# Attention biases added by VectorE in the pass that takes the maximum

## The diff under test

The scores are computed negated and divided by the slope (the gain of q carries the factor). One VectorE instruction reads the bank, adds a table of distances from SBUF, multiplies by the slope, writes the sum to SBUF and takes the row minimum; ScalarE's exp with scale -1 then reads SBUF. In FOX one matmul for each head spreads the gate sums over 128 rows, and ScalarE copies them to SBUF as that head's table; the causal matmul stays. The compressed scores get one more VectorE product. DIFF's sub-norm is cut into four events in slots of their own. At the start the loads from the second weight block on wait until x has landed.

```diff
+            put(TT * h - 2, "FB", h)
...
-            put(last, "SUB", i)
-            put(last + (5 if i < TT - 1 else 1), "SUN", i)
+            put(last, "SUQ", i)
+            put(last + (1 if i < TT - 1 else 0), "SUB", i)
+            put(last + (3 if i < TT - 1 else 1), "SUG", i)
+            put(last + (6 if i < TT - 1 else 1), "SUN", i)
             if i < TT - 1:
-                put(last + 7, "OT", i)
+                put(last + 8, "OT", i)
...
+        def bias_of(m, u):
+            kind, h, c, i = u
+            s0, n = span(u)
+            if m == FOX:
+                return fb[:, h % 2, 0:n], 1.0
+            c0 = 384 - P * i + s0
+            return (distW if kind == "win" else distD)[:, c0:c0 + n], SLOPES8[h if m == NSA else 2 * h + 1]
+        def scores_at(m, j, n):
+            return prob_f[j % TT][:, 0:n] if m == FOX else prob[:, j % 4, 0:n]
...  SyncE
             sp.dma_start(par[:, :], params).then_inc(par_in, 16)
+            sp.wait_ge(x_in[TT - 1], 16)
             load(1, KD * 32)
...  ScalarE
-                        act.wait_ge(max_ready, unit_no(m, j) + 1)
-                        dst = prob_f[j % TT][:, 0:n] if m == FOX else prob[:, j % 4, 0:n]
-                        nc.scalar.activation(dst, ps[b][:, 0:n], ACT.Exp, bias=nmx[:, j:j + 1],
-                                             accum_out=lsum[:, j:j + 1]).then_inc(psum_free[b], 1)
+                        free(act, ("S", m, j))
+                        p = scores_at(m, j, n)
+                        nc.scalar.activation(p, p, ACT.Exp, scale=-1.0, bias=nmx[:, j:j + 1],
+                                             accum_out=lsum[:, j:j + 1]).then_inc(exp_done, 1)
...
+                    elif what == "FB":
+                        full(act, ("FB", j))
+                        if j > 1:
+                            free(act, ("S", FOX, TT * (j - 1) - 1))
+                        b = place[("FB", j)][0]
+                        nc.scalar.activation(fb[:, j % 2, :], ps[b][:, :], ACT.Copy).then_inc(psum_free[b], 1)
...  VectorE
-                        nc.vector.tensor_reduce(nmx[:, j:j + 1], bank(("S", m, j))[:, 0:n], AX.X, ALU.max, negate=True).then_inc(max_ready, 1)
+                        if m == FOX and j % TT == 0:
+                            free(dve, ("FB", h))
+                        if j >= 4 and m == DIFF:
+                            dve.wait_ge(comb_ready, j // 2 - 1)
+                        elif j >= 4:
+                            full(dve, ("A", m, j - 4))
+                        bias, slope = bias_of(m, units[j])
+                        b = place[("S", m, j)][0]
+                        nc.vector.tensor_tensor_reduce(scores_at(m, j, n), ps[b][:, 0:n], bias, slope, 3e38, ALU.add, ALU.min,
+                                                       nmx[:, j:j + 1]).then_inc(psum_free[b], 1)
...
+                        pv = pc[:, j % 2].rearrange("p e a n -> p (e a) n")
+                        nc.vector.tensor_tensor(pv, pv, slope_c[:, :].unsqueeze(2).to_broadcast([P, 8, 32]), ALU.mult).then_inc(pc_scaled, 1)
...  TensorE
-                        nc.tensor.matmul(dst, sel[:, h, :], fT[:, 0:n], start=True, stop=False)
-                        nc.tensor.matmul(bk[:, n - P:n], identr[:, :], causal[:, :], start=False, stop=False)
...
-                        nc.tensor.matmul(dst, slopeI[:, sl, :], dist[:, c0:c0 + n], start=True, stop=False)
-                    nc.tensor.matmul(dst, q_hl[:, qh, t], k_hh[:, kh, s0:s0 + n], start=False, stop=False)
-                    done(("S", m, j), nc.tensor.matmul(dst, q_hl[:, qh, t], k_ll[:, kh, s0:s0 + n], start=False, stop=True))
+                    nc.tensor.matmul(dst, q_hl[:, qh, t], k_hh[:, kh, s0:s0 + n], start=True, stop=False)
+                    ins = nc.tensor.matmul(dst, q_hl[:, qh, t], k_ll[:, kh, s0:s0 + n], start=False, stop=m != FOX)
+                    if m == FOX:
+                        ins = nc.tensor.matmul(bk[:, n - P:n], identr[:, :], causal[:, :], start=False, stop=True)
+                    done(("S", m, j), ins)
...
+                    elif what == "FB":
+                        bk = begin(("FB", j))
+                        done(("FB", j), nc.tensor.matmul(bk[:, :], sel[:, j:j + 1].to_broadcast([P, P]), fT[:, :], start=True, stop=True))
```

More of the change, by code:

```diff
@@ L46 @@
 C_END = C_FOXB + 8
-K_ID, K_D, K_W, K_M, K_DC, K_SEL, K_VALID, K_U = 0, 128, 640, 1152, 1280, 1408, 2432, 2433
-K_END = 3329
+K_ID, K_D, K_W, K_M, K_DC, K_SEL, K_VALID, K_U = 0, 128, 640, 1152, 1280, 1408, 1416, 1417
+K_END = K_U + 896
 NSA, DIFF, FOX = 0, 1, 2
@@ L165, in attention_events @@
     for h in range(8 if m == FOX else 0):
+        if h:
+            put(TT * h - 2, "FB", h)
         last = TT * h + TT - 1
@@ L173, in attention_events @@
         if m == DIFF:
-            put(last, "SUB", i)
-            put(last + (5 if i < TT - 1 else 1), "SUN", i)
+            put(last, "SUQ", i)
+            put(last + (1 if i < TT - 1 else 0), "SUB", i)
+            put(last + (3 if i < TT - 1 else 1), "SUG", i)
+            put(last + (6 if i < TT - 1 else 1), "SUN", i)
             if i < TT - 1:
-                put(last + 7, "OT", i)
+                put(last + 8, "OT", i)
         elif i < TT - 1:
             put(last + 1, "OT", i)
-    order = {k: n for n, k in enumerate(("S", "C", "CN", "TC", "OC", "G", "SC", "VH", "OH", "OS", "A", "E", "O", "SUB", "SUN", "OT", "WL", "W"))}
+    order = {k: n for n, k in enumerate(("S", "C", "CN", "TC", "OC", "G", "SC", "FB", "VH", "OH", "OS", "A", "E", "O", "SUQ", "SUB", "SUG", "SUN", "OT", "WL", "W"))}
     out = [e for j in sorted(at) for e in sorted(at[j], key=lambda e: order[e[0]])]
@@ L187, in attention_events @@
     if m == FOX:
+        first.append(("FB", 0))
         out += [("G", FILL - tail, FILL), ("W", BI[(m, "gate3")] + 2, None), ("WL", BI[(m, "gate3")] + 2, None)]
@@ L259, in build @@
                 plan(("O", m, e[1]), 2 + pv_index(m, e[1]) % 2)
+            elif e[0] == "FB" and e[1] == 0:
+                plan_t(("FB", 0))
+            elif e[0] == "FB":
+                plan(("FB", e[1]), 2 + e[1] % 2)
             elif e[0] == "VH":
@@ L339, in build @@
         RC = RA + 92 * KB
-        slopeI = at("slopeI", [P, 8, P], f32r, RC)
-        distD = at("distD", [P, S], f32r, RC + 4 * KB)
-        distW = at("distW", [P, S], f32r, RC + 6 * KB)
+        fb = at("fb", [P, 2, S], f32, RC + 9 * KB)
+        distD = at("distD", [P, S], f32, RC + 4 * KB)
+        distW = at("distW", [P, S], f32, RC + 6 * KB)
         causal = at("causal", [P, P], f32r, RC + 8 * KB)
-        sel = at("sel", [P, 8, P], f32r, RC + 9 * KB)
         later = at("later", [P, 896], f32, RC + 13 * KB)
@@ L404, in build @@
         valid = small("valid", [P, 1])
+        q_gain = small("q_gain", [P, 9])
+        slope_c = small("slope_c", [P, 8])
+        sel = small("sel", [P, 8], f32r)
         kss = small("kss", [HD, 1])
@@ L437, in build @@
         rstd_ready = sem("rstd_ready")
-        max_ready = sem("max_ready")
+        exp_done = sem("exp_done")
+        gain_ready, pc_scaled = sem("gain_ready"), sem("pc_scaled")
         comb_ready = sem("comb_ready")
@@ L510, in build, with gain_of @@
         QK_CHUNK = {"nq": 0, "sw": 4, "dq": 0, "dk": 4, "fq": 0, "fk": 4}
[L512 to L515, removed]
+        def gain_of(name, c, rows=slice(0, P)):
+            if name[1] == "q":
+                n = {"nq": c, "dq": 4 + c, "fq": 8}[name]
+                return q_gain[rows, n:n + 1]
+            n = {"sw": C_KG + 1 + c // 2, "dk": C_KG + 3, "fk": C_KG + 4}[name]
+            return par[rows, n:n + 1]
+        def bias_of(m, u):
[7 more added lines that the diff above has]
+            return prob_f[j % TT][:, 0:n] if m == FOX else prob[:, j % 4, 0:n]
         NORM_JOBS = [(m, n) for m in (NSA, DIFF, FOX) for n in PROJ[m] if n in T_CHUNKS]
@@ L671, in post_t @@
                 for c in chunks:
-                    g = gain_at(name, c)
                     chunk = QK_CHUNK[name] + c
@@ L675, in post_t @@
                     if name == "sw":
-                        take_hi(key, k_hh[:, chunk - 4, :], bank(key)[:, :], par[:, g:g + 1])
+                        take_hi(key, k_hh[:, chunk - 4, :], bank(key)[:, :], gain_of(name, c))
                         continue
@@ L680, in post_t @@
                         home = slice(64 * e, 64 * e + 64)
-                        src, gain = bank(key)[home, :], par[home, g:g + 1]
+                        src, gain = bank(key)[home, :], gain_of(name, c, home)
                         if chunk < 4:
@@ L708, in compression @@
                     full(act, ("F",))
-                    nc.scalar.activation(fT[0:8, :], bank(("F",))[0:8, :], ACT.Copy, scale=-1.0).then_inc(hi_taken, 1)
+                    nc.scalar.activation(fT[0:8, :], bank(("F",))[0:8, :], ACT.Copy).then_inc(hi_taken, 1)
             nc.scalar.preload_act_table_set(LN_EXP)
@@ L747, in _ @@
                     compression(1)
+                    act.wait_ge(gain_ready, 1)
```

(78 more changed lines are left out.)

## What the kernel has to compute

```python
# NSA: compressed, selected and window attention, 8 heads (here all 8 blocks are selected)
s_w = einsum('btgrd,bsgd->bgrts', qg, kw) - slope * dist_w
p_w = masked_softmax(s_w, (dist_w >= 0) & (dist_w < WINDOW))
# DIFF: two maps for each of 4 heads
s = einsum('bthcd,bshcd->bhcts', qc, k) - slope * dist
p = masked_softmax(s, dist >= 0)
a = p[:, :, 0] - lam * p[:, :, 1]
ob = rms_norm(a @ v, subln_g) * (1 - lam_init)
# FOX: 8 heads, F = cumsum of the log forget gate
s = einsum('bthd,bshd->bhts', qc, k) + F[t] - F[s]
p = masked_softmax(s, t >= s)
```

## Where the time went without the edit

| what | before |
|---|---|
| time, median of 3 | 1017.06 us (1016.77 to 1017.61) |
| the profiled execution | 1016.97 us, span 1015.2 us |
| busy: TensorE, VectorE, ScalarE, GpSimd | 98%, 56%, 40%, 14% |
| chain that ended last | TensorE 90%, VectorE 5%, ScalarE 2% |
| busy from 100 to 150 us | TensorE 49.88, VectorE 40.84, ScalarE 25.47 us |
| row maximum, x128 | 61.1 us, mean 478 ns |

### Profiler output for the unedited kernel

How to read it: one execution, slowest core, us unless ns; L and a number is a source line. 1 busy time by engine, 2 the same in 40 slices (tenths; PEclk the granted TensorE clock), 3 DMA queues, 4 the chain that set the end, 5 groups by cost and what they waited for, 6 DMA issues and landing times.

```text
span 1015.2 us, 12840 instructions
## 1 busy us (share of the span) xinstructions
PE 992.7 (98%) x4989; PEld 831.6 (82%) x4989; DVE 567.8 (56%) x1031; ACT 403.5 (40%) x744; POOL 144.1 (14%) x172
## 2 busy tenths in 40 slices
PE   6999999999999988999999999999999999999998
PEld 5778889998888867888888788888888888888887
DVE  5747887763565666456655554476645656622213
ACT  5336454534345444525656533433223223212110
POOL 2200000010002011140444340021211121200000
PEclk9999999999999999999999999999999999999999
DMA  6521110102322111322211125223223223223222
GB/s 249 210 72 54 42 43 1 43 1 87 121 83 83 47 45 49 110 83 84 83 42 42 43 83 207 83 84 111 97 84 110 98 83 110 97 84 109 99 83 83
DMA packets 13692, 86.89 MB, mean 86 GB/s; under 512 B 1472, under 2 KB 1984, under 8 KB 4160
## 3 DMA queue, kind: packets, MB, share of 16 engines
q1 hardware_dynamic: 13632, 86.07, 23.9%
HBM read 83.96 MB, written 2.10 MB: 85 GB/s over the span
## 4 chain that ended last, share of the span: by engine, by line
PE 90%; DVE 5%; ACT 2%; issue 1%; DMA 1%; POOL 1%; SPq 0%; ACTq 0%; DVEq 0%
PE ps L1377 22%; PE ps L1379 22%; PE ps L1378 22%; PE ps L1569 9%; PE ps L1405 4%; PE ps L1540 3%; PE ps L1527 2%; PE ps L1528 1%; PE ps L1525 1%; DVE nmx L1107 1%; DVE wl L903 1%; DMA par<-params 1%; PE ps L1554 1%; PE ps L1432 1%; DVE pt_l L1129 1%
## 5 line engine op out<-in xcount | busy, mean ns | idle before, releaser
L903 DVE TENSOR_TENSOR wl<-raw,wh 128x512 fp32r<-128x512 f32 (+2 forms) x118 | 172.3, 1465 | 130.2 <-ACT wh L614 128.8
L614 ACT ACTIVATE wh<-raw 128x2048 fp32r<-128x2048 f32 (+1 forms) x58 | 109.4, 1886 | 151.3 <-PE ps L1379 138.8
L1377 PE MATMUL ps<-aT_h,wh 128*128 128x512 f32 (+1 forms) x376 | 146.8, 390 | 1.1 <-DVE aT_l L912 1.1
L1378 PE MATMUL ps<-aT_l,wh 128*128 128x512 f32 (+1 forms) x376 | 146.5, 390 | 0.0
L1379 PE MATMUL ps<-aT_h,wl 128*128 128x512 f32 (+1 forms) x376 | 146.4, 389 | 0.0
L1377 PE MATMUL ps<-wh,aT_h 128*128 128x512 f32 x256 | 102.2, 399 | 0.0
L1379 PE MATMUL ps<-wh,aT_l 128*128 128x512 f32 x256 | 100.1, 391 | 0.0
L1378 PE MATMUL ps<-wl,aT_h 128*128 128x512 f32 x256 | 99.8, 390 | 0.0
L775 ACT ACTIVATE prob<-ps,nmx 128x128 f32<-128x128 f32 (+3 forms) x96 | 49.7, 518 | 89.9 <-DVE nmx L1107 89.7
L1377 PEld LDWEIGHTS ps<-aT_h,wh 128*128 128x128 f32 (+1 forms) x376 | 70.0, 186 | 16.6 <-DVE wl L903 1.3
L1379 PEld LDWEIGHTS ps<-aT_h,wl 128*128 128x128 f32 (+1 forms) x376 | 70.0, 186 | 15.4
(11 more groups left out here) (231 smaller groups left out, 1818.4 us busy)
## 6 DMA issues: line engine op xcount, KB each, us to landing
raw<-wblk SPq DMA_DIRECT2D x72, 1024.0 KB, 4.8
x<-x SPq DMA_DIRECT2D x4, 512.0 KB, 5.3
w_sb<-w SPq DMA_DIRECT2D x1, 2048.0 KB, 9.2
hid<-x SPq DMA_DIRECT2D x1, 2048.0 KB, 8.8
out<-outt SPq DMA_DIRECT2D x8, 256.0 KB, 2.0
stage<-consts SPq DMA_DIRECT2D x1, 1216.5 KB, 11.5
later<-consts SPq DMA_DIRECT2D x1, 448.0 KB, 12.8
par<-params SPq DMA_DIRECT2D x1, 204.5 KB, 8.7
```

Source lines behind the costliest of these rows:

```text
L614: nc.scalar.activation(wh[b % 2][:, 0:n], raw[b % RING][:, 0:n], ACT.Copy).then_inc(hi_ready, 4)
L903: ins = nc.vector.tensor_tensor(wl[b % RING][:, cols], raw[b % RING][:, cols], wh[b % 2][:, cols].bitcast(f32), ALU.subtract)
L1377: nc.tensor.matmul(dst, a_h, b_h, start=start, stop=False)
L1378: nc.tensor.matmul(dst, a_h, b_l, start=False, stop=False)
```

## Measured

Faster: a run takes 1.5% less time than it did.

The kernel took 1001.3 us (median of 4, 1000.92 to 1001.76) against 1016.95 us before: the ratio is 0.9845, 95% interval 0.9828 to 0.9862, or 15.7 us less. The profiled execution took 1001.37 us, its span is 999.5 us.

The account below looks back on a forecast made before the run. TensorE, busy 98% of the span, was taken to bound the kernel. Matmuls 13.4 and 2.8 us (16 together), bank release 5, sub-norm and loads 1, less VectorE's 1 to 2, gave about 21 us: 996 us, range 988 to 1004.

Parts of the forecast that it names:

- The position matmuls: NSA and DIFF on TensorE: removing their 96 position matmuls saves 13.4 us, counted by the spacing of matmul starts.
- FOX was to gain 2.8 us: FOX on TensorE: 32 gate matmuls (4.6 us) become eight of 512 columns (1.8 us); the causal matmul stays.
- The earlier bank release: Score banks come free after VectorE's pass, not ScalarE's exp: 5 us back of TensorE's 7.9 us wait for that exp.
- The sub-norm and the input loads together: DIFF's staggered sub-norm and the input loads put first at the start give about 1 us.
- VectorE's price of 1 to 2 us in NSA: VectorE's longer pass mostly falls into idle time; from 100 to 150 us, at 82% busy, it costs 1 to 2 us.
- the case of a doubled pass: Combined instruction takes twice the maximum's 478 ns: 61 us more on VectorE, limiting NSA, about 1022 us; slower: chance 0.04.

## Afterwards

### Why the prediction was right in the time, and wrong in most of its terms

The main cause of the gain, and its largest single part, is not the moved bias. It is that the steps of DIFF's sub-norm stand in slots of their own, so that VectorE no longer stops for GpSimd's square root while complete scores wait behind it. The kernel before with nothing but these slots changed took 1008.53 us against 1017.86 us, and its DIFF stage went from 104.4 to 95.6 us: 8.8 of the 15.7 us. The rest of the change, the moved bias above all, gives another 9.8 us in NSA (6.2) and DIFF (3.6), and takes 2.6 us back in FOX; all else took 0.4 us more. The changed kernel with the old slots took 1012.78 us against 1017.79 us, 5.0 us less.

996 us (988 to 1004) was forecast and 1001.3 us came. The direction and the range held, the range partly by luck: three terms of the sum promised about 13 us too much, and one about 8 us too little, so that about 21 us stood against a measured 15.7.

- **The position matmuls were put at 13.4 us (the terms as printed add up to 13.3), and are worth 10.7 us.** Putting them back into the changed kernel cost 7.2 us in NSA and 3.5 in DIFF. The spacing of matmuls, 0.23 us for 512 columns, holds only where nothing else ends last: from DIFF's last query tile to the end of its stage, the eight matmuls counted at 1.8 us gave 0.1. TensorE waited there 0.6 us for VectorE, which was busy 3.89 of 4.00 us between 372 and 376 us. The kernel before without these matmuls gained only 0.7 us in DIFF, since the old slots held the stage.
- **FOX was to gain 2.8 us, and lost 2.6 us.** The sum counted 24 matmuls and nothing else. FOX's stage took 85.7 to 85.8 us in all kernels with its old work and 88.4 us in all with the new; with FOX alone put back the kernel took 998.75 us. TensorE already waited there before, 3.1 us for exp, and afterwards 5.9 us, for ScalarE's high parts, VectorE's low parts and VectorE's minimum. Whatever the 24 matmuls gave, the engines that TensorE waits for took more: they got eight copies by ScalarE of 582 ns, an exp of 726 instead of 688 ns for 512 columns, and 32 read-outs of 82 ns. Which of them counts most stays open.
- **The earlier bank release was to give 5 us, and gave at most 0.4 us in DIFF.** The last link of the wait (bank, exp) was read for its cause. With the old slots and no position matmuls DIFF took 103.7 us where ScalarE's exp frees the banks and 103.3 us where VectorE does, and TensorE still waited 4.5 us for them there. With the new slots and the position matmuls kept it took 95.6 and 95.5 us, and TensorE waited for no bank in either.
- **The sub-norm and the input loads together were put at 1 us; the slots alone gave 8.8 us, and 11.3 us in the changed kernel.** No row stood behind the term. TensorE's own wait for the normalised tile was 1.8 us; what had the size is among VectorE's waits in the kernel before, 15.0 us in four stops of up to 4.3 us for GpSimd's root. VectorE looks harmless by its busy share of 56%, but it takes the maximum of every unit, and a stop in its queue stops the scores behind it. Moving only ScalarE's first guess of the root back beside the multiplication cost 7.0 us of DIFF and 7.3 us of the kernel. Of the 11.3 us some 1.6 can be TensorE's clock, granted at 0.50, the lower of its two levels, for 3 us in DIFF with the old slots there. The input loads showed nothing beyond the 1 us by which the rest of the kernel differs from run to run. The waits before (us in total, times, longest):

```profile
DVE otok L1186 <- POOL sy L1345: 15.0, 4, 4.3
...
DVE hss L1182 <- ACT sq L821: 3.0, 4, 0.8
...
PE ps L1405 <- DVE otok L1186: 1.8, 3, 1.0
```

- **VectorE's price of 1 to 2 us in NSA was right.** In NSA's first 32 units the changed kernel took 50.3 us and the kernel before without position matmuls 49.1. The instruction itself was cheaper than estimated: 685 ns for 512 columns, as the maximum alone, and 82 ns of read-out, 10.5 us over 128 units where 13 to 19 were estimated. So the case of a doubled pass did not come.

The Trainium skill, "Perfetto Trace Analysis", section "Per-engine timelines", says that ScalarE, VectorE and GpSimd work strictly first in, first out, where TensorE may pull weight loads ahead. The trace agrees: VectorE stood still for 4.20 us before the multiplication, with complete scores waiting behind it.

### What to carry to other kernels

In an engine that feeds the bottleneck, look for single long stops in its queue, not for its busy share: an instruction that waits for a slow chain on a third engine belongs so many slots behind the start of that chain as the chain is long. A wait of the bottleneck names the last link; follow it through the queues of the engines behind it before a gain is put to that link. Take the price of removed matmuls only in stages where TensorE doesn't wait, and test one part of a compound change alone before the whole is credited to its main idea.

### What the runs showed of the hardware that was not expected

VectorE's combined instruction, which reads a bank and a table from SBUF, adds, scales, writes and takes the minimum, took the time of the plain maximum, but for its read-out of 82 ns: 685 against 685 ns for 512 columns and 554 against 554 for 384.

ScalarE's exp became slower by reading SBUF instead of PSUM, and by the same amount for every length: 400 against 366 ns for 128 columns, 721 against 687 for 512. Its new scale of -1 is not the reason: with that scale and the bank read, FOX's exp took 690 ns for 512 columns. The Trainium skill, "VectorE: DVE Perf Modes", section "The TRN2 errata", gives ScalarE a fixed cost of 224 cycles for a source in SBUF and 172 for one in PSUM at 1.2 GHz, 43 ns apart as an estimate from the page. The trace agrees in kind, with 34 ns.

In the kernel before, GpSimd's small steps on 128x4 values took 0.20 us each and started 0.28 us apart, so a chain of twelve is 3.3 us long.
